# An unused 96-byte tile ahead of the scratch tiles of a decoder trunk

**Trace summary.** How to read it: one execution, slowest core, us unless ns; L and a number is a source line. 1 busy time by engine, 2 the same in 40 slices (tenths; PEclk the granted TensorE clock), 3 DMA queues, 4 the chain that set the end, 5 groups by cost and what they waited for, 6 DMA issues and landing times.

```text
span 1346.8 us, 18649 instructions
## 1 busy us (share of the span) xinstructions
PE 1296.4 (96%) x6348; PEld 1071.2 (80%) x6348; DVE 994.2 (74%) x950; ACT 810.9 (60%) x801; POOL 45.8 (3%) x90
## 2 busy tenths in 40 slices
PE   8999899999899998999999999999999999999996
PEld 7988778888688877887887887887887887887885
DVE  5645754444454476988988988988988988988886
ACT  4354443333445444777777777777777777777774
POOL 3101100000100100000000000000000000000000
PEclk9997999999899989999999999999999999999998
DMA  9722255557453232998998999999998999997990
GB/s 323 253 84 94 79 173 187 187 187 250 141 170 112 95 139 80 341 367 308 356 366 310 352 366 309 353 366 311 351 366 307 356 366 309 352 366 256 346 367 38
DMA packets 265867, 351.37 MB, mean 261 GB/s; under 512 B 11748, under 2 KB 230884, under 8 KB 265828
## 3 DMA queue, kind: packets, MB, share of 16 engines
q1 hardware_dynamic: 264820, 347.19, 75.7%
q0 software_dynamic: 1008, 3.67, 0.8%
HBM read 349.77 MB, written 1.05 MB: 260 GB/s over the span
## 4 chain that ended last, share of the span: by engine, by line
PE 94%; DVE 3%; ACT 2%; issue 1%; DMA 0%; POOL 0%; DVEq 0%; POOLq 0%; ACTq 0%
PE psum L1313 28%; PE psum L1314 27%; PE psum L1315 27%; PE psum L1552 2%; PE psum L1340 2%; PE psum L1443 1%; PE psum L1343 1%; PE psum L1296 1%; PE psum L1628 1%; PE psum L1627 1%; PE psum L1637 1%; PE psum L1658 1%; PE psum L1657 0%; DMA gain<-in_mix_norm 0%; DVE rows L859 0%
## 5 line engine op out<-in xcount | busy, mean ns | idle before, releaser
L848 DVE TENSOR_TENSOR w_low<-raw,w_high 128x2048 fp32r<-128x2048 f32 x329 | 752.9, 2293 | 171.3 <-ACT w_high L543 170.9
L543 ACT ACTIVATE w_high<-raw 128x2048 fp32r<-128x2048 f32 x329 | 628.7, 1914 | 116.5 <-PE psum L1315 116.5
L1313 PE MATMUL psum<-w_high,act_high 128*128 128x512 f32 x1008 | 403.3, 400 | 4.2 <-DVE act_low L866 3.1
L1315 PE MATMUL psum<-w_high,act_low 128*128 128x512 f32 x1008 | 395.0, 392 | 0.0
L1314 PE MATMUL psum<-w_low,act_high 128*128 128x512 f32 x1008 | 393.4, 390 | 0.0
L1313 PEld LDWEIGHTS psum<-w_high,act_high 128*128 128x128 f32 x1008 | 189.8, 188 | 41.6 <-DVE act_low L866 3.8
L1315 PEld LDWEIGHTS psum<-w_high,act_low 128*128 128x128 f32 x1008 | 189.6, 188 | 41.2
L1314 PEld LDWEIGHTS psum<-w_low,act_high 128*128 128x128 f32 x1008 | 190.1, 189 | 36.8
L1313 PE MATMUL psum<-w_high,hid_high 128*128 128x512 f32 x440 | 175.3, 398 | 9.7 <-DVE hid_low L1130 9.7
L1314 PE MATMUL psum<-w_low,hid_high 128*128 128x512 f32 x440 | 175.4, 399 | 0.0
L1315 PE MATMUL psum<-w_high,hid_low 128*128 128x512 f32 x440 | 172.8, 393 | 0.0
(11 more groups left out here) (197 smaller groups left out, 924.7 us busy)
## 6 DMA issues: line engine op xcount, KB each, us to landing
raw<-in_moe_w_gate SPq DMA_DIRECT2D x176, 512.0 KB, 4.4
raw<-in_moe_w_up SPq DMA_DIRECT2D x176, 512.0 KB, 5.5
raw<-in_moe_w_down SPq DMA_DIRECT2D x88, 1024.0 KB, 5.6
raw<-in_w_in SPq DMA_DIRECT2D x24, 1024.0 KB, 8.9
raw<-in_dense_w_gate SPq DMA_DIRECT2D x22, 512.0 KB, 3.7
raw<-in_dense_w_up SPq DMA_DIRECT2D x22, 512.0 KB, 4.7
raw<-in_dense_w_down SPq DMA_DIRECT2D x11, 1024.0 KB, 4.7
raw<-in_w_out SPq DMA_DIRECT2D x8, 1024.0 KB, 5.5
```

What stands on the lines that cost most here:

```text
L543: act.activation(w_high[:, split, :], raw[:, slot, :], ACT.Copy).then_inc(high_done, 1)
L848: dve.tensor_tensor(w_low[:, split, :], raw[:, slot, :], w_high[:, split, :].bitcast(F32), ALU.subtract).then_inc(low_done, 1)
L1313: pe.matmul(dst, lhs_high, rhs_high, start=first, stop=False)
L1315: return pe.matmul(dst, lhs_low, rhs_high, start=False, stop=last)
```

**Old kernel.**

| | before |
|---|---|
| time, median of 3 runs | 1349.67 us (1349.09 to 1350.91) |
| span of the profiled execution | 1346.8 us |
| TensorE busy | 1296.4 us (96%) |
| VectorE busy | 994.2 us (74%) |
| ScalarE busy | 810.9 us (60%) |
| chain that ended last, TensorE's share | 94% |
| HBM read | 349.77 MB |

**Task.**

```python
def _swiglu(u, w_gate, w_up, w_down):
    hid = jax.nn.silu(jnp.einsum('bsd,df->bsf', u, w_gate)) * jnp.einsum('bsd,df->bsf', u, w_up)
    return jnp.einsum('bsf,fd->bsd', hid, w_down)

def _moe(u, router_w, w_gate, w_up, w_down):
    ...
    y = combine[..., 0:1] * _swiglu(u, w_gate[0], w_up[0], w_down[0]).astype(jnp.float32)
    for e in range(1, N_EXPERTS):
        y = y + combine[..., e:e + 1] * _swiglu(u, w_gate[e], w_up[e], w_down[e]).astype(jnp.float32)
    return y.astype(u.dtype)

def reference(x, ...):
    h = x
    for layer in range(DEPTH):
        u = _rmsnorm(h, mix_norm[layer])
        h = h + _token_mixer(u, w_in[layer], ..., w_out[layer])
        u = _rmsnorm(h, ffn_norm[layer])
        ...
            h = h + _swiglu(u, dense_w_gate[i], dense_w_up[i], dense_w_down[i])
        ...
            h = h + _moe(u, router_w[i], moe_w_gate[i], moe_w_up[i], moe_w_down[i])
    return _rmsnorm(h, final_norm)
```

**Patch.** One tile of 24 float32 per partition, 96 bytes, is declared behind `forget_col` and in front of the region that mixer and FFN share. Nothing reads or writes it. Every tile of that region moves up by 96 bytes in each partition; before the change the region begins 32 bytes past a multiple of 128, and after it at a multiple of 128. The sizes of nearly all large tiles in it are multiples of 128 bytes, so they move in the same way. The tiles ahead of it (`raw`, `w_high`, `w_low`, `resid`, `rows`, `act_high`, `act_low` and the constants) stay where they are. No instruction is added or removed.

```diff
@@ -110,6 +110,7 @@
         den = sb("den", [P, TB, HEADS], F32)
         rden = sb("rden", [P, TB, HEADS], F32)
         forget_col = sb("forget_col", [P, TB, H_FOX], F32)
+        sb("line_fill", [P, 24], F32)
 
 
         mixer = ExitStack()
```

**Effect.** Faster: a run takes 0.71% less time than it did.

| | before | after |
|---|---|---|
| time, median | 1349.11 us (1348.33 to 1350.91, 5 runs) | 1339.62 us (1336.59 to 1343.04, 5 runs) |
| ratio, 95% interval | | 0.9929 (0.9916 to 0.9941) |
| span of the profiled execution | 1346.8 us | 1341.3 us |

What follows compares the result with a forecast made beforehand. TensorE was taken to bound the experts; 7.7 us from 1320 matmuls with hid tiles plus 0.7 us from gather and scatter, 1349.7 - 8.4, gave 1341.3 us. Predicted: 1341.5 us, between 1337.5 and 1349.8.

Steps and rivals of the forecast that it cites:

- TensorE sets the pace, so a shorter matmul comes off the end: Eight experts: TensorE is busy 760.84 of 780 us, so whatever a matmul saves shortens the kernel if weights keep up.
- The weights kept up: Experts: condition, DMA share already 0.96 at 330 GB/s; rival, weights become the limit, leaving 1.5 us, 1348 us; no separate chance.
- The matmuls whose stationary tile moves go from the slow pace to the fast one: Down projections, experts and dense layer: 1320 matmuls with hid tiles go from 233.3 to 227.5 ns, saving 7.7 us.
- to a multiple of 128: Down projections: hid tiles move there from 32 bytes past one; the stationary tile's place is the likely cause of the pace.
- Gather and scatter, 0.7 us: Gather and scatter: 128 more matmuls with tiles of the region, saving 0.7 us.
- The mixers, within 1 us: Mixers: their moved tiles are put at nothing, within 1 us either way.
- The slow pace just after a pause: Act matmuls run at 231.3 ns after a pause; rival: down keeps its slow pace, near 1349.5 us; no separate chance.

**Why the prediction was right, and where its reason was not.**

The forecast was 1341.5 us, and the kernel took 1339.62 us, 9.5 us less than before. The main cause is the pace of the down matmuls, whose stationary operand are the hid tiles (`hid_high`, `hid_low`): the 1320 of them took 7.7 us less in the profiled executions. "Place" below is a tile's start address modulo 256; the w tiles (`w_high`, `w_low`) are the moving operand, and the act tiles (`act_high`, `act_low`) the stationary one of gate and up.

- **TensorE sets the pace, so a shorter matmul comes off the end: right.** One expert went from 100.96 to 99.97 us, and TensorE is still 94% of the chain that ended last. The weights kept up: the DMA share of an expert rose from 1.00 to 1.02 at 345 GB/s, and no wait of ScalarE names a landing.
- **The matmuls whose stationary tile moves go from the slow pace to the fast one: right.** The forecast took 233.3 and 227.5 ns from two stretches of the trace, 5.8 ns a matmul and 7.7 us for 1320. Summed from start to start over all of them, the experts' down matmuls fell from 248.30 to 242.24 us and the dense layer's from 61.45 to 59.78, 7.7 us together, 5.9 ns each. It is not the same everywhere: in the 66 expert steps where down follows right on gate and up, 12 matmuls fell from 2.801 to 2.725 us, 6.3 ns each, and in the other 22, behind turns or the gather, from 2.885 to 2.834, 4.2 ns each. With only the hid tiles moved to their new place the kernel took 1341.94 us, and in the changed kernel with only the hid tiles moved off by 32 bytes 1346.67 us, against 1349.1 and 1339.6.
- **The reason for it, "to a multiple of 128", was wrong, and that it gave the right answer was luck.** The forecast took the start of the stationary tile by itself as the likely cause. With the region at the next multiple of 128 (a fill of 224 bytes) an expert took 100.84 us, and nearly all of the gain was gone. With all tiles from `w_high` on moved by 32 bytes, so that w, act and hid tiles begin off every multiple of 64, an expert took 99.97 us. For these matmuls of 512 columns the pace hangs on the distance between the starts of stationary and moving tile within 256 bytes: with none, 12 matmuls take 2.725 us (five kernels, 2.725 to 2.727); at 32, 96 or 128 bytes they take 2.79 to 2.81, and at 64 bytes 2.757. The fill of 96 bytes was right for this kernel because `w_high` and `w_low` happen to begin 128 bytes past a multiple of 256, and so does the region with it.
- **Gather and scatter, 0.7 us: about right in size, not in reason.** Eight gather matmuls went from 1.62 to 1.59 us from first to last start, eight scatter matmuls likewise, 0.46 us in all over eight experts. But their two tiles moved together and had the same place before and after, so the distance between them does not explain it; the cause is open.
- **Left out of the sum: the act matmuls,** 1.5 us over the eight experts (499.60 to 498.12 us). Their own tiles never moved. Some 0.7 us of it lies between the start of the last act matmul and that of the first down matmul, 237 ns before and 227 after in 66 steps, so it belongs to the change of place of the hid tiles. Another 0.4 us is in the first eleven matmuls behind the turns of `hidden` (transposes by TensorE), and the last 0.4 around gather and scatter. The slow start behind a turn stays with only the hid tiles moved and is gone with only them off, so it goes with other tiles of the region. `hidden` is one of them and is turned against `ident`, which did not move; but no run moved `hidden` alone, so that it is the cause is not shown. The three parts, 7.7, 0.5 and 1.5 us, are the 9.7 us that experts and dense layer gained.
- **The mixers, within 1 us: not contradicted, but not measured well either.** Experts and dense layer gave 8.02 and 1.70 us, 9.7 together; the medians differ by 9.5. The two profiled executions can't tell, since after the change the mixers ran at a lower granted clock (0.94 against 0.96 and 0.95) and took 4.5 us longer. With the region 256 bytes further on, at the same place, the first mixer took 186.58 us at 0.96, where it took 187.54 before the change at the same granted clock, and the second 160.55 us at 0.94, where it took 158.32 at 0.95.
- **The slow pace just after a pause**, which the forecast held against itself, has indeed another source: it is there in all eleven kernels, fast ones too (in the changed kernel the second to the seventh matmul behind a turn are 229 to 235 ns apart, those from the eleventh on 227).

A rival is that the stationary tiles collide with what ScalarE and VectorE write into the w tiles at the time. The slow pace does not need either writer: before the change, in the steps where down follows right on gate and up, 38 of the second to eleventh down matmuls ran while ScalarE wrote no w tile, 236.5 ns apart, and 98 while VectorE wrote none, 231.2 ns apart; after it they are 226.7 ns apart in either case.

The Trainium skill, "TensorE: Matmul & The Clock Gate", section "Back-to-back issue gap", says that the spacing of matmuls in a real kernel is set by the weight load and the matmul together. The runs agree in so far as moving either tile changed the spacing, from 227 to 233 ns. The section "Step-by-step: what each phase is for" of the same page says that loading the next tile's weights does not take SBUF read bandwidth from the running matmul, as there are two read ports. Here the measurement differs: the pace went from 227 to 233 ns by nothing but where the two tiles begin relative to each other, so the two reads do not seem to be independent of each other's address. Which of them waits, if it is the reads at all, no run shows.

**What to carry to other kernels.**

Where equal matmuls of 512 columns run at two paces, compare the start addresses of their stationary and moving tiles modulo 256, and try them alike; the difference here was 6 ns in 233, 2.7% of a matmul of 512 fp32r columns, for a tile of 96 unused bytes. Measure it for each shape: matmuls of 256 columns in the same program were 3 ns faster with unlike places (116.7 against 119.9 ns, with the act tiles moved by 32 bytes). A fill tile is tied to the layout: any tile added or resized ahead of it can undo it, so it is better to fix the places of the tiles that TensorE reads together than to pad once. And a pad that "aligns" and helps is no proof that alignment was the cause: move the pad on by the supposed unit, and move everything together, before writing the rule down.

**What the runs showed of the hardware.**

- A w tile as moving operand and a stationary tile that begin at different places within 256 bytes cost 5 to 7 ns in a matmul of 512 fp32r columns at the full clock (2.79 to 2.81 us for 12 against 2.725), 64 bytes apart about half (2.757). It was not expected that a shift of 128 bytes would cost as much as one of 32 or 96.
- With 256 columns, in the mixers, where the w tile is stationary and the act tile moves, it is not so. In a stretch of 120 such matmuls they start 119.9 ns apart with like places. With the act tiles 32 bytes past the w tiles' place they start 116.7 ns apart, faster, and with the w tiles moved instead (w at 160, act at 0) 119.9 ns.
- The duration of the weight load in the trace does not show it: 188 ns with hid tiles before and after.
- Left open: gather and scatter have both tiles in the region and so always the same place, and yet eight of their matmuls mostly took 1.62 us with the region at place 32 and 1.59 after the change and with all tiles moved by 32 or 128. Over the eleven kernels this time goes with the place of the region against that of the act tiles: 1.59 or 1.60 us where they are 0 or 128 bytes apart, 1.60 at 64 bytes, and 1.61 to 1.62 in the three kernels where they are 32 bytes off a multiple of 128. Why tiles that these matmuls do not read should matter was not separated. Nor was it tried whether the effect is there with bf16 operands.
